# Products of token rows and decayed keys in three single-pass terms, and earlier squares of the memory keys, in a hybrid decoder step on eight cores

## The edit

The token rows (`x_rows`) are split into a high part (ACT cast) and a low part (DVE subtraction), and so are the decayed keys (`kx_parts`: ACT writes the high part from PSUM, DVE the low one). Each product of 256 fp32 columns becomes an F32R product of 512 columns, high rows times both key parts side by side, and one of 256, low rows times the high keys, summed into the first half of the same bank. So each of the 8 feature blocks has a bank of its own where two shared one; ACT evicts the first half with the gain, and DVE then adds the second half (`add_cross_term`), which frees the bank. `qass` is moved ahead of the rotary products. The squares of the memory keys move on ACT from behind the four page groups to a place ahead of the last group's root.

```diff
-    f += [("kxT", t) for t in range(4)] + [("kvss", 0), ("kvss", 1), ("hk", 0), ("hk", 1), ("kpss", 0), ("kpss", 1)]
-    f += [("hk", 2), ("hk", 3)]
+    f += [("kxT", t) for t in range(4)] + [("kvss", 0), ("kvss", 1)]
+    f += [("hk", d) for d in range(4)] + [("kpss", 0), ("kpss", 1)] + [("hk", d) for d in range(4, KD)] + ["qass"]
     f += [(n, c) for n in ("kprep", "kprot") for c in range(2)]
-    f += ["qass"] + [("kn", j, c) for j in range(PAIRS) for c in range(2)]
+    f += [("kn", j, c) for j in range(PAIRS) for c in range(2)]
...
# TensorE
-            pe.wait_ge(S("rows_in"), 64)
-            for n in range(4):
-                if n == 2:
+            pe.wait_ge(S("x_low_rows"), 4)
+            for d in range(KD):
+                if d == 4:
                     pe.wait_ge(S("sqkp"), 2)
                     for c in range(2):
                         summed(("kpss", c), ones[kp_rows(c), 0:ROPE], [sqkp[kp_rows(c), 0:HALF]], HALF, 64 * c)
-                o = reopen(pe, ("hk", n))
-                for e in range(2):
-                    d = 2 * n + e
-                    for t in range(4):
+                o = reopen(pe, ("hk", d))
+                for t in range(4):
+                    if d == 0:
                         taken(pe, ("kxT", t))
-                        ins = mm(o[:, e * 2 * P:(e + 1) * 2 * P], x_rows[:, t, d * P:(d + 1) * P], kx_rows[:, t, :],
-                                 start=(t == 0), stop=(t == 3))
-                filled(ins, ("hk", n))
+                    high, low_rows = (rows[:, d * P:(d + 1) * P] for rows in x_parts[t])
+                    mm(o[:, :], high, kx_parts[:, t, :, :].rearrange("p i c -> p (i c)"), start=(t == 0),
+                       stop=(t == 3), skip_group_check=True)
+                    ins = mm(o[:, 0:2 * P], low_rows, kx_parts[:, t, 0, :], start=False, stop=(t == 3),
+                             skip_group_check=True)
+                filled(ins, ("hk", d))
+            pe.wait_ge(S("sq_own"), 1)
+            summed("qass", ones, [sq_own[:, k * M:(k + 1) * M] for k in range(KQ)], M)
             pe.wait_ge(S("kpn"), 2)
...
# ScalarE
+            def rows_high(t):
+                act.wait_ge(S("rows_in"), 64)
+                nc.scalar.copy(x_parts[t][0], x_rows[:, t, :]).then_inc(S("x_high_rows"), 1)
+
+            for t in range(2):
+                rows_high(t)
             act.wait_ge(S("ends"), 3)
...
             A(e_q, dq, ACT.Exp, scale=1.0 / TAU).then_inc(S("decay"), 1)
+            for t in range(2, 4):
+                rows_high(t)
...
-                freed(A(kx_rows[0:m, t, :], o[0:m, 0:2 * P], ACT.Copy, scale=stat[0:m, 8 + t:9 + t]), ("kxT", t))
+                A(kx_parts[0:m, t, 0, :], o[0:m, 0:2 * P], ACT.Copy, scale=stat[0:m, 8 + t:9 + t]).then_inc(S("kx_high"), 1)
...
-                o = full(act, ("hk", n))
-                for e in range(2):
-                    d = 2 * n + e
-                    ins = A(hk[:, d, :], o[:, e * 2 * P:(e + 1) * 2 * P], ACT.Copy, scale=gain("mix", d))
-                freed(ins, ("hk", n))
+                o = full(act, ("hk", d))
+                A(hk[:, d, :], o[:, 0:2 * P], ACT.Copy, scale=gain("mix", d)).then_inc(S("hk_sum"), 1)
...
                 if j + 4 < NPG:
                     page_high(j + 4)
+                if j == NPG - 1:
+                    full(act, "scn")
+                    for n in range(2):
+                        taken(act, ("xk", n))
+                        A(sqkm[:, 2 * n:2 * n + 2, :], kmT[:, 2 * n:2 * n + 2, :], ACT.Square).then_inc(S("sqkm"), 1)
                 if j % 4 == 3:
...
-            full(act, "scn")
-            for n in range(2):
-                taken(act, ("xk", n))
-                A(sqkm[:, 2 * n:2 * n + 2, :], kmT[:, 2 * n:2 * n + 2, :], ACT.Square).then_inc(S("sqkm"), 1)
...
# VectorE
             V.tensor_tensor(ex[:, :, 0:PRE], ex[:, :, 0:PRE], zk[:, :, 0:PRE], ALU.mult).then_inc(S("kx"), 1)
+            for t in range(4):
+                dve.wait_ge(S("x_high_rows"), t + 1)
+                V.tensor_tensor(x_parts[t][1], x_rows[:, t, :], x_parts[t][0], ALU.subtract).then_inc(S("x_low_rows"), 1)
             for c in range(2):
                 rooted_row(("kva", 1, c), c, ckvT[:, 1, cols(c)])
...
+            for t in range(4):
+                m = min(P, PRE - t * P)
+                o = full(dve, ("kxT", t))
+                dve.wait_ge(S("kx_high"), t + 1)
+                freed(V.scalar_tensor_tensor(out=kx_parts[0:m, t, 1, :], in0=o[0:m, 0:2 * P], scalar=stat[0:m, 8 + t:9 + t],
+                                             in1=kx_parts[0:m, t, 0, :], op0=ALU.mult, op1=ALU.subtract), ("kxT", t))
+
+            def add_cross_term(d):
+                o = full(dve, ("hk", d))
+                dve.wait_ge(S("hk_sum"), d + 1)
+                freed(V.scalar_tensor_tensor(out=hk[:, d, :], in0=o[:, 2 * P:4 * P], scalar=gain("mix", d),
+                                             in1=hk[:, d, :], op0=ALU.mult, op1=ALU.add), ("hk", d))
+
             for c in range(2):
                 refine(("kv", c))
...
+            for d in range(4):
+                add_cross_term(d)
             for c in range(2):
                 refine(("kp", c))
...
+            for d in range(4, KD):
+                add_cross_term(d)
             for c in range(2):
                 o = full(dve, ("kprep", c))
```

More of the change, by code:

```diff
@@ L281, in build @@
         kp_tmp, w_kT = view(kp_all, 0, 2, NK), view(kp_all, 0, PAIRS, KR)
+        with ExitStack() as parts:
+            x_high = view(sb("x_high", 2 * D, F32R, extent=parts), 0, 2, D)
         keys_all = sb("knT", PAIRS * NK)
+        x_parts = [(w_high[:, t, :] if t < 2 else x_high[:, t - 2, :], view(low[2], t * D, D)) for t in range(4)]
         knT = view(keys_all, 0, PAIRS, NK)
-        kx_rows = view(keyed, 0, 4, 2 * P)
+        with ExitStack() as parts:
+            kx_parts = view(sb("kx_parts", 4 * 4 * P, F32R, extent=parts), 0, 4, 2, 2 * P)
+        root_km = view(sb("root_km", 4 * 4 * P), 0, 2, 2, 4 * P)
         hk = view(keyed, 4 * 2 * P, KD, 2 * P)
@@ L345, in build @@
         sqkm = view(keys_all, 2 * MH * MV, XH, NM)
-        root_km = sb("root_km", 1024)
         pair = [ctx.enter_context(nc.psum_tensor(f"bank{n}", [P, 512], F32)) for n in range(8)]
@@ L416, in root_tiles @@
             if isinstance(name, tuple):
-                at = (root_km, roots)[name[1]]
-                return at[:, 0:512], at[:, 512:1024]
+                return root_km[:, name[1], 0, :], root_km[:, name[1], 1, :]
             if name == "mem":
@@ L625, in _ @@
                     summed((name, c), const(w)[kp_rows(c), :], [kp_tmp[kp_rows(c), 0, 0:HALF]], HALF)
-            pe.wait_ge(S("sq_own"), 1)
-            summed("qass", ones, [sq_own[:, k * M:(k + 1) * M] for k in range(KQ)], M)
             pe.wait_ge(S("kvb_in"), 16)
@@ L664, in _ @@
             o, st = reopen(pe, "vown"), [reopen(pe, ("S0", p)) for p in range(2)]
-            for n in range(4):
-                taken(pe, ("hk", n))
+            for d in range(KD):
+                taken(pe, ("hk", d))
             values = [slots[slot_of(W["V"] + i)[0]].rearrange("p (k c) -> p k c", k=2) for i in range(4)]
@@ L1639, in _ @@
             ins.then_inc(S("pads"), 1)
-            nc.gpsimd.memset(kx_rows[:, 3, :], 0.0).then_inc(S("kx_pad"), 1)
+            nc.gpsimd.memset(kx_parts[:, 3, :, :].bitcast(F32), 0.0).then_inc(S("kx_pad"), 1)
             nc.gpsimd.memset(kl_p[:, :], 0.0)
@@ L1655, in _ @@
                 gather(page_rows[:, j, :], "page_t", rows_ix[:, j:j + 1], f"page_in{j}")
-            full(pool, ("hk", 3))
+            full(pool, ("hk", KD - 1))
             for g in range(4):
```

## The program it belongs to

```
h = rms_norm(x, g_mix);  k = h @ w_k;  v = h @ w_v
s_new = s * exp(b_last) + einsum('bshk,bshv->bhkv', k * exp(b_last - b), v)
```

```
k = rms_norm((m @ w_xk).reshape(B, N, X_HEADS, X_DIM), g_xk)
```

## The kernel as it stood

| what | value |
|---|---|
| time, median of 3 runs | 353.55 us (352.91 to 353.74) |
| the profiled execution's own time | 355.0 us |
| span of its slowest core | 353.1 us |
| spans of the eight cores | 349.5 to 353.1 us |
| PE busy | 323.9 us (92%) |
| DVE busy | 234.4 us (66%) |
| ACT busy | 177.7 us (50%) |
| chain of waits by engine | PE 70%, DVE 11%, DMA 10%, ACT 4% |
| L619 (hk products): TensorE busy, chain share | 14.2 us, 4.0% |
| TensorE idle before L536, released by the memory squares (ACT L1186) | 3.3 us, once |
| ACT cast to a high part, 128x1024 (L1022) | 1.05 us each |
| DVE subtraction to a low part, 128x1024 (L1290) | 1.26 to 1.29 us each |

### Its profile

How to read it: one execution, slowest core, us unless ns; L and a number is a source line. 1 busy time by engine, 2 the same in 40 slices (tenths; PEclk the granted TensorE clock), 3 DMA queues, 4 the chain that set the end, 5 groups by cost and what they waited for, 6 DMA issues and landing times.

```text
span 353.1 us, 4729 instructions; the slowest of 8 cores (349.5 to 353.1 us)
## 1 busy us (share of the span) xinstructions
PE 323.9 (92%) x1716; PEld 224.9 (64%) x1716; DVE 234.4 (66%) x395; ACT 177.7 (50%) x302; POOL 94.6 (27%) x96
## 2 busy tenths in 40 slices
PE   1799999999999999999969798697899999999995
PEld 0178899889549788888834554346456666666543
DVE  0853811463989599759985695131389999997774
ACT  2425313322652263656534425522588888886661
POOL 2000002732075040366721152445502222200000
PEclk9999999999999999999996799987889999999999
DMA  7999439928307924311079599800669999999971
GB/s 142 316 324 327 171 122 264 267 81 242 121 2 185 327 64 172 93 44 61 0 201 276 152 291 322 321 2 0 226 177 299 316 346 336 340 290 347 324 272 36
DMA packets 20355, 72.37 MB, mean 205 GB/s; under 512 B 2804, under 2 KB 3236, under 8 KB 19948
## 3 DMA queue, kind: packets, MB, share of 16 engines
q1 hardware_dynamic: 18460, 66.09, 59.7%
q0 software_dynamic: 1872, 5.98, 5.8%
HBM read 71.29 MB, written 0.77 MB: 204 GB/s over the span
## 4 chain that ended last, share of the span: by engine, by line
PE 70%; DVE 11%; DMA 10%; ACT 4%; issue 2%; SPq 1%; POOL 1%; DVEq 0%; ACTq 0%
PE bank L867 14%; PE bank L852 12%; PE bank L551 8%; DMA x_rows<-in_ring_w 4%; PE bank L536 4%; PE bank L619 4%; PE bank L764 4%; PE bank L780 3%; PE bank L562 3%; DMA hT<-in_x_t 3%; DMA weight_ring<-in_ring_w 2%; PE bank L634 2%; DVE ss_pg L1525 2%; PE bank L673 2%; PE bank L653 2%
## 5 line engine op out<-in xcount | busy, mean ns | idle before, releaser
L551 PE MATMUL bank<-hT,weight_ring 128*128 128x260 f32 (+1 forms) x160 | 36.6, 428 | 10.0 <-DVE hT L1303 9.9
L551 PEld LDWEIGHTS bank<-hT,weight_ring 128*128 128x128 f32 (+1 forms) x160 | 26.1, 185 | 19.8 <-issue 8.2
L1647 POOL DMA_INDIRECT early<-in_page_t,rows_ix x16 | 17.0, 1061 | 80.1 <-PE bank L602 57.0
L1022 ACT CAST w_high<-weight_ring 128x1024 fp32r<-128x1024 f32 x32 | 33.3, 1048 | 9.3 <-PE bank L852 5.1
L1290 DVE TENSOR_TENSOR ring_low<-weight_ring,w_high 128x1024 fp32r<-128x1024 f32 x24 | 30.2, 1278 | 5.3 <-ACT w_high L1022 5.1
L867 PE MATMUL bank<-w_high,act_high 128*72 128x512 f32 x72 | 29.5, 409 | 4.4 <-DVE act_low L1589 2.4
L1290 DVE TENSOR_TENSOR hT_low<-hT,w_high 128x1024 fp32r<-128x1024 f32 x23 | 28.5, 1261 | 3.3 <-ACT w_high L1022 3.1
L867 PE MATMUL bank<-w_high,act_low 128*72 128x512 f32 x72 | 28.9, 401 | 0.0
L1022 ACT CAST w_high<-x_rows 128x1024 fp32r<-128x1024 f32 x24 | 25.1, 1048 | 6.8 <-DMA x_rows<-in_ring_w 4.0
L1290 DVE TENSOR_TENSOR rows_low<-x_rows,w_high 128x1024 fp32r<-128x1024 f32 x20 | 25.4, 1290 | 4.2 <-ACT w_high L1022 4.1
L1022 ACT CAST w_high<-hT 128x1024 fp32r<-128x1024 f32 x24 | 25.0, 1049 | 5.6 <-PE bank L852 3.0
(11 more groups left out here) (350 smaller groups left out, 658.5 us busy)
## 6 DMA issues: line engine op xcount, KB each, us to landing
weight_ring<-in_ring_w SPq DMA_DIRECT2D x56, 512.0 KB, 10.3
hT<-in_ring_w SPq DMA_DIRECT2D x24, 512.0 KB, 10.3
x_rows<-in_ring_w SPq DMA_DIRECT2D x24, 512.0 KB, 10.3
x_rows<-in_x_rows SPq DMA_DIRECT2D x4, 512.0 KB, 17.4
w_xv<-in_w_xv SPq DMA_DIRECT2D x4, 512.0 KB, 7.6
hT<-in_x_t SPq DMA_DIRECT2D x3, 520.0 KB, 9.5
cst<-in_consts SPq DMA_DIRECT2D x1, 1459.0 KB, 14.6
w_kvb<-in_w_kvb SPq DMA_DIRECT2D x1, 1024.0 KB, 22.3
```

The source lines that it names most:

```text
L551: ins = mm(o[c][at[c]:at[c] + m, 0:HALF], w[:, k, :], hT[:, k, cols(c)], start=(k == 0), stop=(k == KD - 1))
L1022: nc.scalar.copy(w_high[:, m % HIGHS, :], slots[s]).then_inc(S("w_high"), 1)
L1647: pool.indirect_dma_start(dst, None, dram[table], bass.IndirectOffsetOnAxis(ap=index, axis=0)).then_inc(S(sem), 16)
```

## Timing with the edit

Faster: a run takes 0.53% less time than it did.

| | before | after |
|---|---|---|
| ratio of the times | 1 | 0.9947 (95% interval 0.9924 to 0.997) |
| profiled execution: its own time | 355.0 us | 349.45 us |
| span of the slowest core in it | 353.1 us | 347.6 us |
| spans of the eight cores | 349.5 to 353.1 us | 344.0 to 347.6 us |
| PE, DVE, ACT busy | 323.9, 234.4, 177.7 us | 318.7, 243.7, 181.5 us |

The kernel became faster by 0.53%, which on 353.55 us is 1.9 us (1.1 to 2.7 us by the interval). The plain medians of 20 runs each, 354.7 us after and 355.29 us before, also hold executions in which some cores ran at a lower granted clock; the ratio leaves the disturbed executions out. The two profiled executions lie 5.5 us apart, much more than the ratio says, so a difference between these two traces is a cause only if it shows on all cores, and again in another run.

What follows compares the result with a forecast made beforehand. TensorE was taken to set the time around the change: 353.55 us less 2.7 us for the products and 0.8 us for the squares gives 350.05 us; with 0.2 us allowed for waits, 350.2 us was predicted, range 348.6 to 352.4 us.

Steps and rivals of the forecast that it cites:

- main step: At the 32 products of token rows and decayed keys, F32R pairs save 2.7 us on TensorE's path.
- its second: Around the last page sums, squaring the memory keys earlier on ACT saves about 0.8 us.
- Price of the products: F32R products of 512 columns 0.236 us, of 256 columns 0.118 us; 32 pairs 11.3 us in place of 14.0.
- the strongest way to a slower kernel: Short products cost as much as long: pair 0.472 us, stretch 1.1 us longer; with delayed evictions, near 355.4 us; slower: 0.05.
- Splitting in idle time: ACT's casts, about 1.05 us each, fit partly into 8.32 us idle; DVE's subtractions, 5.2 us, fill its idle 5.15 us.
- The delay of the key evictions by DVE's additions: Behind the key products, DVE's cross-term additions could delay the key evictions by another 1.5 us.
- Nothing downstream is tied to a fixed moment: Behind the products, weight loads wait only for slots TensorE frees, so the gain should carry to the end.
- The squares of the memory keys: Both, 1.1 us, fit ACT's 1.5 us idle during the last page sums; score maximum then limits TensorE: about 0.8 us less.
- The sum: Whole kernel: 353.55 - 2.7 - 0.8 = 350.05 us, plus 0.2 us allowed; predicted 350.2 us.
- new small waits: Allowance of 0.2 us added to the forecast time, with no place in the kernel named.

## Looking back

### Why the prediction was right in its main step and wrong in its second

**The main cause: the products.** The measured gain is the shorter stage of the 32 products of token rows and decayed keys: from its first product to the key projection it took 13.8 to 13.9 us on every core of the kernel after and 16.4 to 16.5 us before, 2.6 us less. With this part of the change alone, the kernel took 0.9925 of the time before (0.989 to 0.996), 2.7 us; the squares alone gave 1.0025 (0.9979 to 1.0072).

**Price of the products: right.** The prediction took 0.236 us for an F32R product of 512 columns and half of that for one of 256, 11.3 us for 32 pairs in place of 14.0. They took 0.23 and 0.12 us, 11.3 us in all. Weight loads of the short products are hidden: the fear that a short one might cost as much as a long one, the strongest way to a slower kernel, did not come true. An fp32 product of 256 columns had cost 0.438 us, 3.7 times the short F32R one. The Trainium skill's page "FP8 and Floating Point Precision" (TensorE Precision Notes) gives true FP32 four passes through the array, and the trace is close to that. The Trainium skill's page "TensorE: Matmul & The Clock Gate" (Wait — 56ns, not 53.3ns?) counts 2.5 ns beyond the columns at 2.4 GHz; by that an estimate for these products is 0.216 and 0.109 us, and the measured 0.23 and 0.12 us, some 6 to 10% more, decide.

**Splitting in idle time: right on most cores.** ACT's idle time ahead of its exponentials shrank from 8.32 to 6.44 us and was not used up; DVE's four subtractions ended 0.61 us before the eviction behind them could start. The delay of the key evictions by DVE's additions, which the prediction named as a danger, did not come: TensorE's first key projection took 7.21 us after and 7.06 us before.

**"Nothing downstream is tied to a fixed moment": right.** Behind the stage the kernel needs 269 to 270 us whether the stage takes 13.9, 16.5 or, with the short products run twice, 17.8 us (medians of eight cores 269.0, 269.5 to 270.0 and 269.2 us; single cores scatter by more than 1 us).

**The squares of the memory keys: wrong.** The prediction moved both squares into ACT's idle time during the last page sums, said that the score maximum would limit TensorE next, and put 0.8 us on it. The maximum did become the limit: TensorE, which had stood idle 3.3 us for the squares, now stands idle 0.9 us for them and 2.9 us for the maximum. The idle time was misread: ACT had 0.97 us there, not 1.5 us, and the two squares take 1.15 us; but the maximum comes no later for it, 6.5 us behind DVE's start on the last page sums in both kernels. The step that failed is the price of 0.8 us. In the kernel before, TensorE began to transpose the maximum 0.06 to 0.35 us after it was ready (24 traced cores with the squares in the old place), and with the earlier squares 0.06 us after it, so the move could bring 0.3 us at most.

Even that did not reach the time. With the earlier squares TensorE's idle time lies right ahead of the maximum, 2.85 us in one piece and 3.7 us in all in place of 3.2 us (median), and half-clock time (a granted clock of 0.50, 1.2 GHz) that lay ahead of the maximum now lies behind it, 3.4 us in place of 2.4 us (medians): from the maximum to the end of the page sums the mean clock had a median of 0.81 in place of 0.86, and the stretch took 8.9 us in place of 8.5 us (medians of 24 traced cores each). That the idle time sets this clock is argued from where the two lie, not shown by itself. With TensorE's second sum of squares moved ahead of the maximum as well, the idle time right ahead of it was 2.0 us and the stretch took 8.7 us, against 9.8 us in the kernel after measured beside it (medians of eight cores); seven of those cores against one had a mean clock of 0.80 or more, which fits. In the whole time nothing is left: with the squares moved alone the kernel took 1.0025 of the time before (0.9979 to 1.0072), and the median span of cores with a mean granted clock above 0.957 was 351.3 us against 351.2 us.

**The sum.** Predicted were 3.35 us (350.2 us, a ratio of 0.9905); measured were 1.9 us (1.1 to 2.7 us). 0.8 us of the difference are the squares. For the remaining 0.7 us there is no settled cause: the lower clock behind the maximum costs 0.4 us where it is read, but that this reaches the end of the kernel is not shown, and the intervals of the whole change and of the products alone overlap. One loss that the prediction priced at 0.2 us, as "new small waits", was seen on single cores. With the fp32 products, the rotary key that DVE makes behind ACT's evictions was ready 2.2 us before TensorE's first product with it on all 24 traced cores that had them; with the faster ones it is ready 0.7 to 1.25 us before on 29 of 32. Where ACT stalls between evictions for longer than that, TensorE now waits: 3 of the 32 traced cores that had the faster products and were otherwise as the change has them took 14.8, 15.9 and 18.9 us in place of 13.9 us; none of the 24 with the fp32 products left 16.4 to 16.5 us. With the short products run twice, the key was late on three more of eight cores, and the longer stage hid it. The time is that of the slowest core, so one such core can cost the whole gain of an execution. What ACT waits for was not found, the profile names no engine of its core; nor is it known whether the change itself brings these stalls, or how often they happen in runs without a profile.

**What stays open.** Single cores also lose 6 to 8 us when weights for the gate projection come late near 110 to 120 us and TensorE's clock falls behind that wait. It happened on one of 16 traced cores of the kernel before and on one core each of two variants of the kernel after. Whether the change makes it more frequent wasn't tried.

### What to carry to other kernels

A product in fp32 on a path that TensorE sets is worth replacing by three F32R products when the stationary rows and the moving columns can both be split in time that ACT and DVE have idle, and when the high and the low columns lie side by side so that two of the three terms are one product. Before a wait is counted as gain, look up when the next releaser of the same engine comes: idle time that passes from one releaser to another is worth the distance between the two, which here was 0.3 us or less. Then look at where the idle time lies afterwards: here it came to lie right ahead of work that then ran at a lower clock. Where a kernel is timed by its slowest core, a stage that becomes shorter also loses slack that can hide another engine's stalls.

### What was not expected of the hardware

TensorE's granted clock fell to 0.50 around the score maximum on all 64 traced cores, in the kernel before and in every variant, where TensorE had stood idle for 2.9 to 3.8 us. Moving work within this stretch changed what was slowed more than how much was lost: with both sums of squares ahead of the maximum the page sums took 5.20 us in place of 4.17 us. And ACT can stand still for 2 to 5 us between two evictions with no engine of its core named as what it waits for: 2.81 and 4.74 us in the worst case traced.
